# Stick attention's suffix sums with other product widths, and part of the low parts on VectorE

## The chip, the core and the metric

One NeuronCore of a Trainium2 chip runs the whole program. The metric is device time in microseconds (us) from launch to end; lower is better. Engines in the profile: PE is TensorE's products and PEld its weight loads, DVE is VectorE, ACT is ScalarE, POOL is GpSimd, SP is SyncE, which issues most DMAs.

## What is computed

Two transformer blocks follow each other on 512 tokens of width 1024. The first has gated linear attention, block attention, memory attention and a mixture of experts; the second has a gated linear recurrence, stick-breaking attention with 16 heads of 64, and an MLP. The change lies in the stick-breaking attention, which for each head is:

```python
z = jnp.einsum('bhqd,bhkd->bhqk', q_blk, k).astype(jnp.float32) * scale
causal = key_pos[None, :] < q_pos[:, None]
log_1m = jnp.where(causal, jax.nn.log_sigmoid(-z), 0.0)
suffix = lax.cumsum(log_1m, axis=3, reverse=True) - log_1m
att = jnp.where(causal, jnp.exp(jax.nn.log_sigmoid(z) + suffix), 0.0)
return jnp.einsum('bhqk,bhkd->bhqd', att.astype(v.dtype), v)
```

So each weight needs, beside its own score, the sum of `log_1m` over all later keys up to the query.

## The kernel before

All engines run programs written out by hand, in an order that `plan()` lists; semaphores join them. Activations lie transposed (features or keys on the partitions, tokens along the columns).

**Scores.** In the stage `stick` (branches at line 1430 on TensorE, 859 on GpSimd, about 2529 on VectorE) heads are worked in eight pairs p, an even head 2p and an odd head 2p + 1. The scores of a head stand in PSUM as keys by queries, by key block of 128; only the queries from the block on are kept. `SEG` gives the four blocks' places in one row of 1280 columns: block 0 has 512 queries at 0, block 1 384 at 512, block 3 128 at 896, block 2 256 at 1024. ScalarE (line 1556) makes log(1 + exp(-|z|)), VectorE adds max(z, 0) (`log_added`, line 2531) into `Lb`, 1280 columns.

**Suffix sums.** They are products on TensorE that add onto the scores in PSUM: a triangular matrix (`tri_r`, minus the sum over keys of the same block from the key on) and a matrix of -1 (`ones_r`, the sum over a whole later block). TensorE's one-pass 32-bit type (fp32r) rounds its operands, so every operand is split into a rounded high part and a low part, the rest; the products of both are added. `log_parts` (lines 2535 to 2539) makes on VectorE the high part `Lhigh` of `Lb`, then `Ltail`, which is block 2 for its first 128 queries and block 2 plus block 3 for the last 128, and its high part `Ltail_high`; GpSimd (lines 859 and 861) makes `Llow` (without block 3) and `Ltail_low` for every head but head 1, whose low parts VectorE makes (lines 2577 and 2578).

**Products of one head** (`summed_keys`, line 1463). `suffix` has three products with `tri_r` (512, 384 and 256 columns: blocks 0, 1 and 2) and one with `ones_r` that adds block 1 onto block 0 (384). `suffix_high` adds two products of 128 columns in full fp32 for block 3 (`C("negtri")`, `C("negones")`, the operand `Lb` itself) and two of 256 columns that add the tail onto blocks 0 and 1. `suffix_low` is `suffix` with the low parts and two tail products.

**Order.** Between the heads' sums TensorE works on `fill`: the projections `gl` and `ga` for the merge, one tile of 128 columns at a time, 24 products of 512 columns in three passes. Per pair TensorE does: the scores, the values of the pair before (`pair_values`, line 1506), fill 2p - 1, `suffix_high` of the even head, two passes of fill 2p, `suffix_low` of the even head, `suffix_high` and `suffix_low` of the odd head, the last pass of fill 2p. VectorE does per pair: values out (line 2557), log and parts of the even head, eviction of fill 2p - 1 (`fill_out`, line 2563), log and parts of the odd head, eviction of fill 2p. GpSimd does: the low parts of the even head, those of the odd head, then the low parts of two fills' weights (`weights_low`, line 851; ScalarE makes their high parts). A head's odd-numbered buffers are shared by all odd heads, the even-numbered by all even ones.

**Semaphores.** `sp_done` counts finished `Lhigh`, `tail_done` finished `Ltail_high`, `sp_low` GpSimd's low parts, `stick_set` constants and head 1's low parts, `tri_done` finished suffix sums, on which ScalarE's exponential waits. `link` makes VectorE wait for its own instruction's result.

## Time and profile before

| | us |
|---|---|
| runs, median (lowest to highest) | 1732.8 (1732.21 to 1733.33) |
| profiled execution | 1731.78 |
| its span, first to last instruction | 1729.8 |
| PE busy in the span | 1691.6 |
| VectorE, ScalarE, GpSimd busy | 695.9, 604.4, 580.1 |
| the stick stage | about 1018 to 1183 |

The page shows one execution. A line of a timeline merges instructions of one line and kind that follow each other on an engine, and its length runs to the last one's end; products on PE overlap, so the cost of a group of them is read from the distance between starts. In brackets stands the idle time of the engine before the instruction, and what ended it. Groups by line give the count, the busy time and the mean length of one.

### The profile page before, as it was taken

Reading aid. Unit: us, or ns where it says so; the run is one execution under the profiler, and the core shown is the slowest. Engines: PE = TensorE matmul, PEld = TensorE weight load, DVE = VectorE, ACT = ScalarE, POOL = GpSimd, SP = SyncE. Lnnn points to the kernel's source line nnn. Section 1 sums busy time; section 2 is a strip of 40 time slices with the busy share of each in tenths; the row PEclk is TensorE's granted clock in tenths of the full one; section 3 lists DMA queues with packets and bytes.
Section 4 is the critical chain, followed back from the end, with each engine's and each line's share of the span. In section 5 each row is a group of like instructions: output and inputs, shape, how many; then the busy total and the mean of one; then the engine's idle time right before and its main releaser. Section 6 shows DMA issues by size and latency. Waiting matters only on the chain.

```text
span 1729.8 us, 19935 instructions
## 1 busy us (share of the span) xinstructions
PE 1691.6 (98%) x8092; PEld 1172.6 (68%) x8092; DVE 695.9 (40%) x1119; ACT 604.4 (35%) x779; POOL 580.1 (34%) x280
## 2 busy tenths in 40 slices
PE   8999999999999999999999999999999999999998
PEld 5777765344434443437788877777788888888885
DVE  6766535333343333348651023333344421212145
ACT  5665435111000100024751255554333432323233
POOL 2331234122112202014334435554454443434342
PEclk9999999999999999999999999999999999999998
DMA  5221265899999999973212111112242222222301
GB/s 215 74 74 50 78 242 195 369 420 421 421 421 422 421 421 420 422 314 122 78 69 98 49 49 49 49 49 98 90 154 98 97 98 97 98 97 98 124 23 49
DMA packets 79068, 312.74 MB, mean 181 GB/s; under 512 B 3168, under 2 KB 6656, under 8 KB 54272
## 3 DMA queue, kind: packets, MB, share of 16 engines
q1 hardware_dynamic: 78416, 309.85, 46.0%
q8 instruction: 69, 1.13, 0.3%
q0 software_dynamic: 272, 1.05, 0.2%
q10 hardware_dynamic: 288, 0.52, 0.1%
q14 instruction: 23, 0.19, 0.0%
HBM read 307.22 MB, written 4.19 MB: 180 GB/s over the span
## 4 chain that ended last, share of the span: by engine, by line
PE 89%; DVE 6%; ACT 2%; issue 1%; POOL 1%; DMA 0%; POOLq 0%; SPq 0%; DVEq 0%; ACTq 0%
PE ps L928 44%; PE ps L1313 13%; PE ps L980 7%; PE ps L1337 7%; PE ps L1266 4%; PE ps L926 3%; PE ps L1463 2%; PE ps L1282 2%; PE ps L1283 1%; PE ps L1448 1%; PE ps L1506 1%; PE ps L1430 1%; DVE sb_xT L2406 1%; DVE sb_h_low L2124 1%; ACT sb_slot L1556 1%
## 5 line engine op out<-in xcount | busy, mean ns | idle before, releaser
L851 POOL TENSOR_TENSOR sb_w_parts<-sb_slot,sb_w_parts 128x2048 fp32r<-128x2048 f32 x59 | 274.8, 4659 | 379.1 <-ACT sb_w_parts L1556 379.1
L928 PE MATMUL ps<-sb_h_high,sb_w_parts 128*128 128x512 f32 x1120 | 268.3, 392 | 0.0
L928 PEld LDWEIGHTS ps<-sb_h_high,sb_w_parts 128*128 128x128 f32 x1120 | 210.1, 188 | 47.0 <-issue 3.1
L1556 ACT ACTIVATE sb_w_parts<-sb_slot 128x2048 fp32r<-128x2048 f32 x59 | 112.8, 1913 | 195.7 <-PE ps L928 186.8
L1313 PE MATMUL ps<-sb_slot,sb_hT 128*64 128x512 f32 x768 | 171.1, 594 | 0.0
L928 PE MATMUL ps<-sb_hidden_high,sb_w_parts 128*128 128x512 f32 x704 | 165.0, 389 | 0.0
L928 PEld LDWEIGHTS ps<-sb_hidden_high,sb_w_parts 128*128 128x128 f32 x704 | 132.1, 188 | 27.5
L815 POOL TENSOR_TENSOR sb_tile_parts<-sb_slot,sb_tile_parts 128x1024 fp32r<-128x1024 f32 x32 | 78.5, 2456 | 180.6 <-ACT sb_tile_parts L1556 180.6
L928 PE MATMUL ps<-sb_h_low,sb_w_parts 128*128 128x512 f32 x560 | 138.0, 389 | 0.0
L1313 PEld LDWEIGHTS ps<-sb_slot,sb_hT 128*64 128x64 f32 x768 | 53.5, 137 | 106.2 <-issue 106.2
L837 POOL TENSOR_SCALAR sb_chosen<-sb_cst,sb_small 128x256 fp32r<-128x256 f32 x28 | 25.3, 921 | 293.5 <-PE ps L1266 293.5
L928 PEld LDWEIGHTS ps<-sb_h_low,sb_w_parts 128*128 128x128 f32 x560 | 105.1, 188 | 21.9
L1556 ACT ACTIVATE sb_hT<-ps 128x512 f32<-128x512 f32 x50 | 29.9, 597 | 237.3 <-PE ps L1313 124.5
L2406 DVE TENSOR_TENSOR sb_xT<-ps,sb_xT 128x512 f32<-128x512 f32 x128 | 79.9, 682 | 57.1 <-PE ps L1283 57.1
L851 POOL TENSOR_TENSOR sb_tile_parts<-sb_slot,sb_tile_parts 128x1024 fp32r<-128x1024 f32 x32 | 78.0, 2442 | 69.4 <-ACT sb_tile_parts L1556 66.8
L1965 DVE TENSOR_TENSOR sb_xT<-ps,sb_xT 128x512 f32<-128x512 f32 x48 | 33.1, 691 | 163.4 <-PE ps L928 139.6
L928 PE MATMUL ps<-sb_h_high,sb_tile_parts 128*128 128x512 f32 x384 | 94.3, 397 | 0.1
L1556 ACT ACTIVATE sb_tile_parts<-sb_slot 128x1024 fp32r<-128x1024 f32 x64 | 67.7, 1059 | 71.2 <-PE ps L928 62.8
L980 PE MATMUL ps<-sb_h_high,sb_tile_parts 128*128 128x512 f32 x320 | 83.7, 413 | 8.9 <-ACT sb_h_high L1556 7.4
L1556 ACT ACTIVATE sb_slot<-ps 128x1280 f32<-128x1280 f32 (+5 forms) x79 | 58.9, 781 | 70.0 <-PE ps L1463 47.2
L928 PEld LDWEIGHTS ps<-sb_h_high,sb_tile_parts 128*128 128x128 f32 x384 | 70.8, 188 | 18.0 <-issue 1.4
L1556 ACT ACTIVATE sb_y_high<-ps 128x512 fp32r<-128x512 f32 x32 | 17.4, 595 | 180.6 <-PE ps L1337 180.6
(344 smaller groups left out, 2682.3 us busy)
## 6 DMA issues: line engine op xcount, KB each, us to landing
sb_slot<-w_up SPq DMA_DIRECT2D x24, 2048.0 KB, 14.7
sb_slot<-w_gate SPq DMA_DIRECT2D x24, 2048.0 KB, 14.6
sb_slot<-w_down SPq DMA_DIRECT2D x21, 2048.0 KB, 15.3
sb_slot<-w_in SPq DMA_DIRECT2D x14, 2048.0 KB, 7.9
sb_R<-w_down SPq DMA_DIRECT2D x11, 2048.0 KB, 15.2
sb_slot<-tiles SPq DMA_DIRECT2D x32, 512.0 KB, 3.4
sb_R<-w_gate SPq DMA_DIRECT2D x8, 2048.0 KB, 14.3
sb_R<-w_up SPq DMA_DIRECT2D x8, 2048.0 KB, 15.1
```

Of the source, the lines that this page charges most:

```text
L815: nc.gpsimd.tensor_tensor(w1_parts[g % 2][1], raw1[g % SLOTS1], w1_parts[g % 2][0].bitcast(F32), ALU.subtract).then_inc(w1_low, 1)
L851: nc.gpsimd.tensor_tensor(low, raw_part(g), high.bitcast(F32), ALU.subtract).then_inc(w_low, 1)
L926: ins = nc.tensor.matmul(o, h[:, k, t * P:(t + 1) * P], w[:, k % (KD // 2), :], start=first, stop=last)
L928: ins = nc.tensor.matmul(o, w[:, k, at:at + P], h[:, k, :], start=first, stop=last)
L980: ins = nc.tensor.matmul(o[:, 0:width], w[w_part][:, k, :], h[h_part][:, k, :], start=first and (w_part, h_part) == (0, 0) and k == ks[0], ...
L1266: ins = nc.tensor.matmul(o, h[:, t, k * P:(k + 1) * P], chosen[:, t, :], start=(t == 0 and part == 0), stop=(t == TT - 1 and part == 1))
L1282: nc.tensor.matmul(o, y_high[:, j * P:(j + 1) * P], sel[:, :], start=True, stop=False)
L1313: ins = nc.tensor.matmul(ps_[b * CAP:(b + 1) * CAP, bank0, :], xgT[:, k, at:at + CAP], w[:, b, kk * 512:(kk + 1) * 512], start=(k == 0), s ...
L1337: ins = nc.tensor.matmul(ps_[b * CAP:(b + 1) * CAP, 5 + col_, :], hidT[:, k, b * CAP:(b + 1) * CAP], w[:, b, kk * D + col_ * 512:kk * D + ...
L1463: return nc.tensor.matmul(ps_[:, 3 * (h % 2) + o // 512, o % 512:o % 512 + w_], stationary, L, start=False, stop=False, skip_group_check=True)
L1556: return nc.scalar.activation(dst, src, f, **kw)
L2406: v.tensor_tensor(xT[:, j, :], ps_[:, b, :], xT[:, j, :], ALU.add).then_inc(m_["add"], 1)
```

## The change

The two blocks 0 and 1, and then block 1 with block 3, are taken in wider products: `suffix` has three products with `tri_r` over columns 0 to 512, 512 to 1024 (blocks 1 and 3 together) and 1024 to 1280, and two with `ones_r` of 128 columns (block 1 onto block 0, block 3 onto block 2, each for the first queries alone). It is called for both parts, so the fp32 products of block 3 go and block 3 gets a low part. A new tile `Lsum` holds block 1 plus the tail, that is the sum of blocks 1 to 3, over the last 256 queries; `suffix_sums` adds the tail onto block 1 and `Lsum` onto block 0 with two products of 256 columns. `Lsum` and its parts lie in the place of constants that are no longer read and at the end of `w_parts`.

VectorE makes `Lsum` and `Lsum_high` for each head; for the odd head it also makes `Lsum_low`, `Ltail_low` and, but for head 1, columns 896 to 1280 of `Llow`. GpSimd makes for the even head all 1280 columns of `Llow`, then waits for the high parts and makes `Lsum_low` and `Ltail_low`; for the odd head it makes 896 columns of `Llow` alone. `tail_done` now counts five steps per pair (`tails`): `Lsum` made (GpSimd starts on this one), both high parts made, and for the odd head VectorE's low parts made. TensorE waits for the second before a head's `suffix_sums`, and for the third before the odd head's low sums, beside `sp_low`. VectorE waits for its own steps before it reads them.

```diff
--- before.py
+++ after.py
@@ -339,7 +339,9 @@
         with ExitStack() as third:
             F = third.enter_context(nc.sbuf_tensor("sb_F", [P, 1024], F32))
         F_parts = sb("F_parts", 1024, F32R)
-        cst = sb("cst", NCONST)
+        with ExitStack() as consts:
+            cst = consts.enter_context(nc.sbuf_tensor("sb_cst", [P, NCONST], F32))
+        sum_parts = sb("sum_parts", NCONST, F32R)
         prm = sb("prm", NGAIN)
         small = sb("small", 288)
         table_i = sb("table_i", 32, I32)
@@ -491,6 +493,10 @@
         Ltail = [view(F, 512 * i, 256) for i in range(2)]
         Ltail_low = [view(F_parts, 512 * i, 256) for i in range(2)]
         Ltail_high = [view(F_parts, 512 * i + 256, 256) for i in range(2)]
+        below = CONST["reset"][0]
+        Lsum = [view(cst, below + 256 * i, 256) for i in range(2)]
+        Lsum_low = [view(sum_parts, below + 256 * i, 256) for i in range(2)]
+        Lsum_high = [view(sum_parts, below + 512, 256), WP[:, 2 * PAN - 256:2 * PAN]]
         att = [view(slot[4], 1280 + 1280 * i, 1280) for i in range(2)]
         tri_r, ones_r = WP[:, 3840:3968], WP[:, 3968:4096]
         ident_b, bias_b = (small[:, 112 + 64 * i:176 + 64 * i].bitcast(BF16) for i in range(2))
@@ -551,6 +557,11 @@
         lam_exp, lam_done = sem("lam_exp"), sem("lam_done")
         yl_done = sem("yl_done")
         tail_done = sem("tail_done")
+
+        def tails(h, part):
+
+            return 5 * (h // 2) + 2 * (h % 2) + part
+
         z_done, sp_log, sp_done, sp_low, stick_set, tri_done, att_done, pv_done, pv_out = (
             sem(n) for n in ("z_done", "sp_log", "sp_done", "sp_low", "stick_set", "tri_done", "att_done", "pv_done", "pv_out"))
         merge_done = sem("merge_done")
@@ -854,11 +865,14 @@
                 if st[0] == "stick":
                     for p_ in range(KD):
                         for h in (2 * p_, 2 * p_ + 1) if p_ else (0,):
-                            pool.wait_ge(tail_done, h + 1)
-                            for c, w_ in ((0, 896), (1024, 256)):
-                                ins = nc.gpsimd.tensor_tensor(Llow[h % 2][:, c:c + w_], Lb[h % 2][:, c:c + w_],
-                                                              Lhigh[h % 2][:, c:c + w_].bitcast(F32), ALU.subtract)
-                            ins = nc.gpsimd.tensor_tensor(Ltail_low[h % 2], Ltail[h % 2], Ltail_high[h % 2].bitcast(F32), ALU.subtract)
+                            pool.wait_ge(tail_done, tails(h, 1))
+                            w_ = 896 if h % 2 else 1280
+                            ins = nc.gpsimd.tensor_tensor(Llow[h % 2][:, 0:w_], Lb[h % 2][:, 0:w_], Lhigh[h % 2][:, 0:w_].bitcast(F32),
+                                                          ALU.subtract)
+                            if h % 2 == 0:
+                                pool.wait_ge(tail_done, tails(h, 2))
+                                nc.gpsimd.tensor_tensor(Lsum_low[0], Lsum[0], Lsum_high[0].bitcast(F32), ALU.subtract)
+                                ins = nc.gpsimd.tensor_tensor(Ltail_low[0], Ltail[0], Ltail_high[0].bitcast(F32), ALU.subtract)
                             ins.then_inc(sp_low, 1)
                         if not p_:
                             pool.wait_ge(stick_set, 3)
@@ -1457,40 +1471,38 @@
                         scores(0)
                         continue
 
-                    def summed_keys(h, jt, at, w_, stationary, L):
-
-                        o = SEG[jt][0] + at
-                        return nc.tensor.matmul(ps_[:, 3 * (h % 2) + o // 512, o % 512:o % 512 + w_], stationary, L,
+                    def onto(h, at, w_, stationary, L):
+
+                        return nc.tensor.matmul(ps_[:, 3 * (h % 2) + at // 512, at % 512:at % 512 + w_], stationary, L,
                                                 start=False, stop=False, skip_group_check=True)
 
                     def suffix(h, L):
 
-                        for jt in range(3):
-                            c, w_ = SEG[jt]
-                            ins = summed_keys(h, jt, 0, w_, tri_r, L[h % 2][:, c:c + w_])
-                        c, w_ = SEG[1]
-                        return summed_keys(h, 0, P, w_, ones_r, L[h % 2][:, c:c + w_])
+                        for at, w_ in ((0, 512), (512, 512), (1024, 256)):
+                            onto(h, at, w_, tri_r, L[h % 2][:, at:at + w_])
+                        onto(h, P, P, ones_r, L[h % 2][:, SEG[1][0]:SEG[1][0] + P])
+                        onto(h, SEG[2][0] + P, P, ones_r, L[h % 2][:, SEG[3][0]:SEG[3][0] + P])
+
+                    def suffix_sums(h, tail, total):
+
+                        onto(h, SEG[1][0] + P, 2 * P, ones_r, tail[h % 2])
+                        return onto(h, 2 * P, 2 * P, ones_r, total[h % 2])
 
                     def suffix_high(h):
                         pe.wait_ge(sp_done, h + 1)
                         suffix(h, Lhigh)
-                        c, w_ = SEG[3]
-                        last = Lb[h % 2][:, c:c + w_]
-                        summed_keys(h, 3, 0, P, C("negtri"), last)
-                        summed_keys(h, 2, P, P, C("negones"), last)
-                        pe.wait_ge(tail_done, h + 1)
-                        for jt in range(2):
-                            summed_keys(h, jt, (2 - jt) * P, 2 * P, ones_r, Ltail_high[h % 2])
+                        pe.wait_ge(tail_done, tails(h, 2))
+                        suffix_sums(h, Ltail_high, Lsum_high)
 
                     def suffix_low(h):
                         if h == 1:
                             pe.wait_ge(stick_set, 3)
                         else:
                             pe.wait_ge(sp_low, max(h, 1))
+                        if h % 2:
+                            pe.wait_ge(tail_done, tails(h, 3))
                         suffix(h, Llow)
-                        for jt in range(2):
-                            ins = summed_keys(h, jt, (2 - jt) * P, 2 * P, ones_r, Ltail_low[h % 2])
-                        ins.then_inc(tri_done, 1)
+                        suffix_sums(h, Ltail_low, Lsum_low).then_inc(tri_done, 1)
 
                     def pair_values(p):
 
@@ -2536,7 +2548,19 @@
                         (c2, _), (c3, _) = SEG[2:4]
                         v.tensor_copy(Ltail[h % 2][:, 0:P], Lb[h % 2][:, c2:c2 + P])
                         link(v.tensor_tensor(Ltail[h % 2][:, P:2 * P], Lb[h % 2][:, c2 + P:c2 + 2 * P], Lb[h % 2][:, c3:c3 + P], ALU.add))
-                        v.tensor_copy(Ltail_high[h % 2], Ltail[h % 2]).then_inc(tail_done, 1)
+                        (c1, _) = SEG[1]
+                        v.tensor_tensor(Lsum[h % 2], Lb[h % 2][:, c1 + P:c1 + 3 * P], Ltail[h % 2], ALU.add).then_inc(tail_done, 1)
+                        v.tensor_copy(Ltail_high[h % 2], Ltail[h % 2])
+                        dve.wait_ge(tail_done, tails(h, 1))
+                        v.tensor_copy(Lsum_high[h % 2], Lsum[h % 2]).then_inc(tail_done, 1)
+                        if h % 2:
+                            dve.wait_ge(tail_done, tails(h, 2))
+                            v.tensor_tensor(Lsum_low[1], Lsum[1], Lsum_high[1].bitcast(F32), ALU.subtract)
+                            ins = v.tensor_tensor(Ltail_low[1], Ltail[1], Ltail_high[1].bitcast(F32), ALU.subtract)
+                            if h > 1:
+                                ins = v.tensor_tensor(Llow[1][:, 896:1280], Lb[1][:, 896:1280], Lhigh[1][:, 896:1280].bitcast(F32),
+                                                      ALU.subtract)
+                            ins.then_inc(tail_done, 1)
 
                     if kind == "stick_scores":
                         for dst, name in ((ident_b, "ident"), (bias_b, "stickbias")):
@@ -2572,10 +2596,7 @@
                         log_parts(2 * p + 1)
                         if not p:
                             dve.wait_ge(sp_done, 2)
-                            dve.wait_ge(tail_done, 2)
-                            for c, w_ in ((0, 896), (1024, 256)):
-                                v.tensor_tensor(Llow[1][:, c:c + w_], Lb[1][:, c:c + w_], Lhigh[1][:, c:c + w_].bitcast(F32), ALU.subtract)
-                            v.tensor_tensor(Ltail_low[1], Ltail[1], Ltail_high[1].bitcast(F32), ALU.subtract).then_inc(stick_set, 1)
+                            v.tensor_tensor(Llow[1], Lb[1], Lhigh[1].bitcast(F32), ALU.subtract).then_inc(stick_set, 1)
                         fill_out(2 * p)
                     values_out(KD - 1)
                     fill_out(len(FILLS) - 1)
```

## Rows read from the trace of the kernel before

**Rows 1.** The page, part 1: TensorE's busy time, share of the span, instructions.

```profile
PE 1691.6 (98%) x8092; PEld 1172.6 (68%) x8092; DVE 695.9 (40%) x1119; ACT 604.4 (35%) x779; POOL 580.1 (34%) x280
```

**Rows 2.** Window, stick stage: PE, PEld, DVE, ACT, POOL busy (instructions); clock; DMA.

```profile
1018.00:1183.00 165.00, 164.22 (x920) 126.18 (x919) 62.35 (x104) 95.06 (x82) 91.08 (x61) 1.00 0.14 50
```

**Rows 3.** Timeline, TensorE, one pair of heads: start, length, engine, line, operation, tiles, count.

```profile
1060.21 0.85 PE L1463 MATMUL ps<-sb_w_parts 128*128 128x512 f32 x4
...
1061.58 3.89 PE L928 MATMUL ps<-sb_h_high,sb_tile_parts 128*128 128x512 f32 x16
...
1065.31 0.85 PE L1463 MATMUL ps<-sb_w_parts 128*128 128x512 f32 x4
...
1066.24 0.88 PE L1463 MATMUL ps<-sb_w_parts 128*128 128x512 f32 x4
...
1067.68 0.97 PE L1463 MATMUL ps<-sb_w_parts 128*128 128x512 f32 x4
...
1068.72 2.03 PE L928 MATMUL ps<-sb_h_low,sb_tile_parts 128*128 128x512 f32 x8
```

**Rows 4.** Timeline of the same pair, VectorE and GpSimd; idle time before in brackets.

```profile
1058.79 0.29 DVE L2539 CAST sb_F_parts<-sb_F 128x256 fp32r<-128x256 f32 x1
...
1059.16 2.82 POOL L859 TENSOR_TENSOR sb_w_parts<-sb_slot,sb_w_parts 128x896 fp32r<-128x896 f32 x2 [6.21 <-DVE sb_F_parts L2539]
...
1060.41 0.69 DVE L2563 TENSOR_TENSOR sb_R<-ps,sb_cst 128x512 f32<-128x512 f32 x1 [1.33 <-PE ps L928]
...
1061.02 1.48 DVE L2531 SCALAR_TENSOR_TENSOR sb_slot<-ps,sb_slot 128x1280 f32<-128x1280 f32 x1
...
1062.54 0.83 DVE L2535 CAST sb_w_parts<-sb_slot 128x1280 fp32r<-128x1280 f32 x1
...
1063.74 0.29 DVE L2539 CAST sb_F_parts<-sb_F 128x256 fp32r<-128x256 f32 x1
1064.11 2.82 POOL L859 TENSOR_TENSOR sb_w_parts<-sb_slot,sb_w_parts 128x896 fp32r<-128x896 f32 x2 [1.42 <-DVE sb_F_parts L2539]
...
1066.90 0.73 POOL L861 TENSOR_TENSOR sb_F_parts<-sb_F,sb_F_parts 128x256 fp32r<-128x256 f32 x1
...
1067.58 2.39 POOL L851 TENSOR_TENSOR sb_tile_parts<-sb_slot,sb_tile_parts 128x1024 fp32r<-128x1024 f32 x1
```

**Rows 5.** Timeline, TensorE, first layer: products of one moving column.

```profile
197.01 1.84 PE L1188 MATMUL ps<-sb_cst,sb_slot 128*128 128x1 f32 x16
```

**Rows 6.** Groups by shape in the stage: count, busy time, mean ns of one, idle before.

```profile
L859 POOL TENSOR_TENSOR sb_w_parts<-sb_slot,sb_w_parts 128x896 fp32r<-128x896 f32 x15 | 31.9, 2128 | 70.3 <-DVE sb_F_parts L2539 70.3
L859 POOL TENSOR_TENSOR sb_w_parts<-sb_slot,sb_w_parts 128x256 fp32r<-128x256 f32 x15 | 11.1, 738 | 0.0
...
L2577 DVE TENSOR_TENSOR sb_w_parts<-sb_slot,sb_w_parts 128x896 fp32r<-128x896 f32 x1 | 1.1, 1092 | 0.1
L2577 DVE TENSOR_TENSOR sb_w_parts<-sb_slot,sb_w_parts 128x256 fp32r<-128x256 f32 x1 | 0.4, 418 | 0.0
```

**Rows 7.** Timeline of pair 0, VectorE and GpSimd.

```profile
1020.81 0.99 DVE L2535 CAST sb_w_parts<-sb_slot 128x1280 fp32r<-128x1280 f32 x1
...
1021.07 1.31 POOL L861 TENSOR_TENSOR sb_F_parts<-sb_F,sb_F_parts 128x256 fp32r<-128x256 f32 x1
...
1021.72 0.74 DVE L2537 COPY sb_F<-sb_slot 128x128 f32<-128x128 f32 x1
```

**Rows 8.** Timeline after the stage, VectorE and GpSimd.

```profile
1186.91 3.50 DVE L1982 TENSOR_TENSOR sb_w_parts<-sb_R,sb_w_parts 128x512 fp32r<-128x512 f32 x2
...
1186.90 2.96 POOL L851 TENSOR_TENSOR sb_tile_parts<-sb_slot,sb_tile_parts 128x1024 fp32r<-128x1024 f32 x1 [5.71 <-ACT sb_tile_parts L1556]
```

**Rows 9.** The same VectorE line by itself: ns min/median/max, first and last start, form.

```profile
L1982 DVE TENSOR_TENSOR sb_w_parts<-sb_R,sb_w_parts x5: 679/681/2900, 1186.3 to 1190.9; 128x512 fp32r<-128x512 f32 x5
```

**Rows 10.** Timeline of pair 0, VectorE and TensorE.

```profile
1017.86 0.29 DVE L2539 CAST sb_F_parts<-sb_F 128x256 fp32r<-128x256 f32 x1
...
1024.91 0.98 PE L1463 MATMUL ps<-sb_w_parts 128*128 128x512 f32 x4
```

## The prediction

> **What bounds the kernel now.** I read the page first: TensorE (PE) is busy for 98% of the span [rows 1]. Then a window over the stick-attention stage, where all edits lie: PE is busy 164.2 of 165 us at the full granted clock, VectorE, ScalarE and GpSimd 62, 95 and 91 us [rows 2]. So time lost or won by PE in this stage is lost or won by the kernel, unless another engine makes PE wait. Then the timeline of one steady pair of heads (p = 2; pairs 1 to 7 look alike, pair 0 is made up differently). On PE [rows 3]: high sums of the even head from 1060.21, sixteen fill products from 1061.58, low sums of the even head from 1065.31, high sums of the odd head from 1066.24, low sums of the odd head from 1067.68, the rest of the fill from 1068.72. A group's cost is the distance to the next start: 1.37 us for the even high sums, 0.93 for the even low ones, and 1.44 and 1.04 for the odd head's, so about 0.18 us of waiting hides in the odd head. The other two engines show for what [rows 4]: VectorE evicts a fill (1060.41), adds the odd head's logs (1061.02), rounds them (1062.54), rounds the tail (1063.74, to 1064.03); GpSimd starts 0.08 us later and ends the odd head's low parts at 1067.63, and PE starts on them at 1067.68. **So two chains meet there**: PE's own work, and the chain fill eviction, VectorE, GpSimd, which starts where PE's even high sums start. They are level today; whichever the change lengthens past the other sets the pair.
>
> **The change on PE.** Per part of a head there are now seven products over 2048 columns, two of them 128 wide. Before: eight in the high part, of which two fp32 ones 128 wide, and six in the low part. The unhindered low part prices a column: 0.93 us / 2048 = 0.45 ns; the same columns plus the fp32 pair cost 1.37, so an fp32 product of 128 columns costs 0.22. No row has a fp32r product 128 wide. From below it costs its columns, 0.06 us; from above the fp32 one's 0.22. I take 0.11: sixteen products of a single column against 128 stationary columns take 1.84 us, the last one's drain included, so at most 0.115 each [rows 5]; a full set of weights takes about that long however few columns follow. A part then costs 1792 x 0.45 ns + 2 x 0.11 = 1.03, two parts 2.06 against 2.30: 0.23 less per head, 3.7 us over 16 heads (7 less by the low price, 3.4 more by the high one; even at 0.17). PE would come to the odd low sums at 1060.21 + 1.03 + 3.73 + 1.03 + 1.03 = 1067.03.
>
> **The change on VectorE and GpSimd.** Counted alone it fits. Prices [rows 6]: a GpSimd subtraction 2.13 us at 896 columns and 0.74 at 256, so 2.17 ns a column and 2.96 at 1280; a VectorE one 1.09 and 0.42, so 0.55 at 384 and 1.50 at 1280. VectorE gains per head an add (0.42) and a cast (0.29 as at 1063.74), and per odd head subtractions of 256, 256 and 384 columns; GpSimd gives up 512 columns of the odd head and takes 384 more on the even one. The new adds of the even head lie in VectorE's idle time before 1060.41 (1.3 us).
>
> **But they do not run beside each other.** In pair 0 [rows 7] VectorE's cast came at 1020.81 into a GpSimd subtraction and took 0.99 (0.83 alone, [rows 4]); GpSimd's next instruction took 1.31 (0.74 alone) and ended after the cast; VectorE's copy of 128 columns, next in line, took 0.74, to just after GpSimd's end. Later a VectorE subtraction that takes 0.68 took 2.90 [rows 9]: begun at 1187.51, it ended at 1190.41, 0.55 after the GpSimd one beside it [rows 8]. So whole instructions take turns, and one that waits goes ahead of the next in line on the other side. Work that VectorE reads from PSUM is not held: the log add at 1061.02 took 1.48 while GpSimd worked [rows 4]. Today the casts end before GpSimd is released, so in pairs 1 to 7 next to nothing collides. The change releases GpSimd before the casts and puts three VectorE subtractions beside it. On the clock of the pair, with turns taken:
> - Even head: the new add replaces the cast at 1058.79 and ends at 1059.21; two casts follow. GpSimd starts at 1059.29, is held by them to 1059.55, and ends its 1280 columns at 1062.5. The sums' and tail's low parts (0.74 each) follow, behind a wait for the second cast, with the odd head's work and the fill's weights queued behind that.
> - Odd head: the cast at 1062.54 meets GpSimd in the sums' low part (to 1063.2) and ends at 1063.9; GpSimd's tail part goes next, to 1064.5; the copy behind it ends at 1064.6, the add at 1064.8, the new add at 1065.25 (1064.16 without the collision).
> - GpSimd's 896 columns: start 1065.33, behind the casts 1065.5, to 1067.65. VectorE's wait for its own cast is met at 1065.65, but the first subtraction gets its turn at 1067.65 and ends at 1067.9 (a held instruction ends some 0.14 sooner than its full length after the other's end, as 0.55 against 0.68 above).
> - Now the turn is GpSimd's: the weights' low part of the next fill is queued right behind and starts without idle time, as at 1067.58 today (2.39, [rows 4]): to 1070.25. Only then do the other two subtractions run (0.28 and 0.47): 1071.0. If GpSimd went first at 1067.65, the end would be the same.
> - PE starts the odd low sums at 1071.05 instead of 1067.68: 3.4 us later. The new waits before the high parts' sums cost nothing (even: met at 1059.65, wanted at 1061.0; odd: 1065.65, wanted at 1066.8). The next fill eviction behind VectorE's subtractions waits for PE anyway. PE's saving ahead of that point goes into the wait; behind it only 1.03 against 1.04 counts (-0.1 to +0.2 by the bounds of the narrow product).
>
> Pair 0 goes another way [rows 10]: the new add starts at 1017.86, GpSimd holds the turn from 1018.6 to 1021.55, and the casts of the two stationary matrices come behind it and behind the sums' low part: 1022.4. Then 1.48 + 0.83 + 0.37 + 0.42 for the odd head's adds and cast, 0.42 for two casts, 0.76 for two subtractions and 1.50 for the whole low part: 1028.25 against 1024.91, 3.35 us.
>
> **Sum**: 7 x 3.37 + 3.35 = 26.9 us on the profiled execution of 1731.8 (span 1729.8 and 2.0 around it), so 1758.7; that execution lies 1.0 under the median of the runs, 1732.8, so 1759.5.
>
> One rule speaks on who goes first. The second VectorE subtraction at 1186.91 began 0.01 us after GpSimd's instruction and still went ahead of it (GpSimd took 2.96 instead of 2.39) [rows 8]; the second cast here would begin 0.05 after GpSimd, so I let it go ahead. The Trainium skill, SBUF — State Buffer, section "SBUF: two separate sides", says that whichever of the two starts first gets the shared ports for the whole instruction and the other fully blocks; the rows agree on the whole instruction, not on the order, and by the rule's order GpSimd goes first and rival 1 holds.
>
> **Rivals.**
> 1. GpSimd goes ahead of the second cast. Even head: GpSimd ends at 1062.35, the cast at 1062.5, the sums' high part waits on PE from 1061.0 to 1062.6, the fill eviction comes 2.0 us late, and the odd chain 0.9 us later than above: 4.3 per pair, 7 x 4.3 + 3.4 = 33.5, 1766.5. For it: GpSimd waiting at 1021.07 won over the copy [rows 7]. Against it: the pair at 1186.9.
> 2. VectorE's three subtractions run on without giving up the turn: 1067.9 + 0.34 + 0.47 = 1068.7, 1.1 per pair and 3.4 for pair 0, +11, 1744. Against it: the copy at 1021.72 and the subtraction at 1187.51 [rows 8], both next in line and both held.
> 3. **Faster**: instructions of these sizes do not hold one another. Place: the odd low parts. VectorE's are ready at 1066.0 and GpSimd's at 1066.4, before PE's 1067.03; it decides as soon as the last of them comes by 1067.7. PE then sets the pair: -3.7 and -1.3 (7 x 0.18 of waiting) = -5.0, so 1728; with the narrow product's bounds 1724.5 to 1735, the upper end if a narrow fp32r product costs like fp32. For it: 0.42 against 0.74 us for 256 columns, and both engines half idle. The Trainium skill, GPSIMD Engine Reference, section "Key points", has VectorE about twice as fast at elementwise work, by which the move pays; the rows agree, 1.8 times at 256 columns. Against it: every row of [rows 7 to 9].
>
> **How the numbers follow.** Forecast 0.48, rival 1 0.22, rival 2 0.13, rival 3 0.17. The range takes in the first three with their bounds: 1740 to 1769. About 0.2% (3.5 us) is what a measurement can tell from no change. Rival 3 is faster by more than that at the middle and low price of the narrow product (0.12) and else within it (0.05); the rest is slower, 0.83.
>
> **What would show it.** Right: the odd low sums starting 10.8 us after the even high ones (7.5 now), VectorE subtractions at the odd head of which one ends soon after GpSimd's 896 columns and the next only after the fill's weights; PE idle before the odd low sums with VectorE as releaser. Rival 1: a second cast of some 3 us and PE waiting within the even high sums. Rival 3: subtractions of 0.42 and 0.55 beside a busy GpSimd, and PE without gaps. The narrow products' start distances show 0.06, 0.11 or 0.22. Wrong above all if the turns are granted otherwise than in the few rows on which I rest them.

## The result, and the profile after

The changed kernel takes 1776.28 us (median of 6 runs, 1774.46 to 1779.44) where the kernel before takes 1732.28 (6 runs, 1731.81 to 1733.33): 1.0254 times as long, interval 1.0243 to 1.0265, or 44.0 us more. The forecast was 27 us more, so the direction held and the size did not. The profiled execution took 1776.23 us, with a span of 1774.4 against 1729.8: the 44.6 us lie in the span.

The head of its page, beside [rows 1]:

```profile
span 1774.4 us, 19917 instructions
...
PE 1704.1 (96%) x8060; PEld 1178.7 (66%) x8060; DVE 761.7 (43%) x1172; ACT 604.2 (34%) x779; POOL 576.0 (32%) x266
```

PE is busy for 12.5 us more, though it has fewer products to run, and idle for 32 more. VectorE is busy for 66 us more, where the added work by the prices of [rows 4, 6] is some 22 us: 0.71 for each head and 1.39 for each odd one. Which engine ends PE's waits is told by the waits of PE in the stretch from 1010 to 1230 us (line that waits, engine, tile and line waited for: us in all, times, longest):

```profile
PE ps L1476 <- DVE sb_w_parts L2561: 19.1, 7, 2.7
PE ps L1476 <- DVE sb_sum_parts L2555: 9.1, 7, 1.3
PE ps L1476 <- DVE sb_w_parts L2599: 1.7, 1, 1.7
PE ps L1476 <- DVE sb_w_parts L2574: 1.5, 1, 1.5
```

Two waits come in each of pairs 1 to 7: 2.7 us before the odd low sums, where the forecast had its one wait (its working gives 1071.05 - 1067.03 = 4.0 us there), and 1.3 us inside the even high sums, as rival 1 had it. The other two rows are pair 0's. A window of one pair, from its even high sums to the next pair's, with two stretches of it (busy us and count of each engine, then the granted clock of PE):

```profile
1069.61:1096.75 27.14, 23.02 (x117) 17.15 (x116) 16.82 (x21) 12.23 (x10) 11.19 (x7) 0.94 0.24 77
...
1081.22:1085.05 3.83, 3.83 (x12) 3.21 (x13) 0.00 (x0) 1.24 (x1) 0.00 (x0) 0.55 0.84 267
1085.06:1096.75 11.69, 11.69 (x68) 7.96 (x67) 5.46 (x9) 8.70 (x7) 3.27 (x2) 1.00 0.23 90
```

The pair takes 27.14 us; it took 21.37 before. And something stands here that no step of the prediction had: in the stretch behind the long wait the granted clock is 0.55, so PE runs nearly all of it at the lower of its two levels (1.2 GHz), and at 1.00 (2.4 GHz) again behind it. [rows 2] have 1.00 throughout. The timeline of the pair shows both things together; it answers to [rows 3] and [rows 4]:

```profile
1068.52 0.29 DVE L2553 CAST sb_F_parts<-sb_F 128x256 fp32r<-128x256 f32 x1
1068.68 2.93 POOL L870 TENSOR_TENSOR sb_w_parts<-sb_slot,sb_w_parts 128x1280 fp32r<-128x1280 f32 x1 [6.33 <-DVE sb_cst L2552]
1068.72 3.04 DVE L2555 CAST sb_sum_parts<-sb_cst 128x256 fp32r<-128x256 f32 x1
1069.61 0.92 PE L1476 MATMUL ps<-sb_w_parts 128*128 128x512 f32 x5
...
1071.68 0.68 DVE L2587 TENSOR_TENSOR sb_R<-ps,sb_cst 128x512 f32<-128x512 f32 x1
...
1071.81 0.39 PE L1476 MATMUL ps<-sb_F_parts,sb_w_parts 128*128 128x256 f32 x1 [1.29 <-DVE sb_sum_parts L2555]
...
1075.49 2.13 POOL L870 TENSOR_TENSOR sb_w_parts<-sb_slot,sb_w_parts 128x896 fp32r<-128x896 f32 x1 [2.22 <-DVE sb_cst L2552]
1075.53 2.24 DVE L2555 CAST sb_w_parts<-sb_cst 128x256 fp32r<-128x256 f32 x1
1076.25 0.90 PE L1476 MATMUL ps<-sb_w_parts 128*128 128x512 f32 x5
...
1077.28 0.92 PE L1476 MATMUL ps<-sb_w_parts 128*128 128x512 f32 x5
...
1077.58 2.41 POOL L862 TENSOR_TENSOR sb_tile_parts<-sb_slot,sb_tile_parts 128x1024 fp32r<-128x1024 f32 x1
1077.81 2.46 DVE L2558 TENSOR_TENSOR sb_sum_parts<-sb_cst,sb_w_parts 128x256 fp32r<-128x256 f32 x1
...
1080.53 0.54 DVE L2561 TENSOR_TENSOR sb_w_parts<-sb_slot,sb_w_parts 128x384 fp32r<-128x384 f32 x1
1081.22 1.55 PE L1476 MATMUL ps<-sb_w_parts 128*128 128x512 f32 x5 [2.73 <-DVE sb_w_parts L2561]
...
1083.10 2.81 PE L942 MATMUL ps<-sb_h_low,sb_tile_parts 128*128 128x512 f32 x8
...
1085.84 0.70 PE L1462 MATMUL ps<-sb_R 64*128 64x512 f32 x2
```

The reader is to see four things:

- **Even head.** The tail's cast at 1068.52 takes 0.29. GpSimd starts at 1068.68, the cast of `Lsum`, as large as the tail's, 0.04 us later, and that one takes 3.04: it ends only after GpSimd's 1280 columns. PE's sums wait for it from within 1069.61 to 1071.81, and VectorE's eviction behind it starts at 1071.68.
- **Odd head.** The same at 1075.49 and 1075.53: GpSimd first, the cast 2.24 us long.
- **The next turn is GpSimd's.** The weights' low part starts at 1077.58, and VectorE's first subtraction, 256 columns, takes 2.46 beside it. The last one ends at 1081.07, and PE starts at 1081.22, 11.6 us after the even high sums (forecast 10.8, before 7.5).
- **Slow products.** Unhindered, a part costs 1.03 us (1076.25 to 1077.28). The odd low sums cost 1.88 (1081.22 to 1083.10) and the rest of the fill 2.74 instead of 1.96.

### The profile page after: what moved, and what is told of

It is laid out like the page before. It is cut to its first block, busy times and chain, and to the rows that moved or that the text cites. A ratio compares the mean times of both kernels' runs of the same rounds, so it can differ in the third digit from the quotient of the medians.

```text
span 1774.4 us, 19917 instructions
## 1 busy us (share of the span) xinstructions
PE 1704.1 (96%) x8060; PEld 1178.7 (66%) x8060; DVE 761.7 (43%) x1172; ACT 604.2 (34%) x779; POOL 576.0 (32%) x266
## 3 DMA queue, kind: packets, MB, share of 16 engines
q8 instruction: 68, 1.11, 0.3%
## 4 chain that ended last, share of the span: by engine, by line
PE 81%; DVE 12%; ACT 4%; issue 2%; POOL 1%; DMA 0%; POOLq 0%; SPq 0%; DVEq 0%; ACTq 0%
PE ps L942 40%; PE ps L1327 13%; PE ps L994 7%; PE ps L1351 6%; PE ps L1280 4%; PE ps L940 2%; ACT sb_slot L1568 2%; PE ps L1296 1%; DVE sb_slot L2543 1%; PE ps L1297 1%; DVE sb_sum_parts L2555 1%; PE ps L1462 1%; DVE sb_sum_parts L2558 1%; DVE sb_w_parts L2555 1%; PE ps L1476 1%
## 5 line engine op out<-in xcount | busy, mean ns | idle before, releaser
L942 PEld LDWEIGHTS ps<-sb_h_high,sb_tile_parts 128*128 128x128 f32 x384 | 70.8, 187 | 20.1 <-DVE sb_R L2587 2.1
L994 PEld LDWEIGHTS ps<-sb_h_high,sb_tile_parts 128*128 128x128 f32 x320 | 60.7, 194 | 26.7 <-issue 8.4
```

Of the source, the lines that this page charges most:

```text
L942: ins = nc.tensor.matmul(o, w[:, k, at:at + P], h[:, k, :], start=first, stop=last)
L994: ins = nc.tensor.matmul(o[:, 0:width], w[w_part][:, k, :], h[h_part][:, k, :], start=first and (w_part, h_part) == (0, 0) and k == ks[0], ...
```

## Experiments

What was to be told apart: whether the GpSimd instructions named above make the waits, whether the lower clock is a cost of its own, and what the two halves of the change, products and moves, cost each. The edits are shown by their main lines; lines that follow from them (counts of semaphores, waits of PE) are left out. Behind each time stands its ratio to the kernel before, with the 95% interval in brackets.

**1. The fill's weights behind VectorE's subtractions.** In pairs 1 to 7 GpSimd waits for the odd head's low parts before it goes on to the weights.

```diff
@@ pool, stick @@
                         if not p_:
                             pool.wait_ge(stick_set, 3)
+                        else:
+                            pool.wait_ge(tail_done, tails(2 * p_ + 1, 3))
```

> The changed kernel, but GpSimd begins the next fill's weights only when VectorE's three subtractions of the odd head are done. Theory T (VectorE's and GpSimd's SBUF instructions take turns, and the weights take the turn between VectorE's first and second subtraction): the first subtraction still ends just after GpSimd's 896 columns, the other two follow in 0.34 and 0.47 us, PE's odd low sums start 2.1 us sooner and PE's wait there falls from 2.7 to about 0.7 us. If PE's clock then stays at its high level, another 1.6 us per pair come back: 7 x 3.7, about 1750 us; if it still falls, 1761. Rival V (VectorE simply has too much work in a row, whatever GpSimd does): the subtractions stay as long as they are, 1776.

Measured: 1752.19 us, 1.0113 [1.0096, 1.0130]: 24.1 us of the 44.0 are gone. Waits of PE in this kernel, 1010 to 1230 us:

```profile
PE ps L1478 <- DVE sb_sum_parts L2557: 9.1, 7, 1.3
PE ps L1478 <- DVE sb_w_parts L2563: 4.7, 7, 0.7
```

Its timeline of the odd head:

```profile
1073.77 2.24 DVE L2557 CAST sb_w_parts<-sb_cst 128x256 fp32r<-128x256 f32 x1
1076.04 0.42 DVE L2560 TENSOR_TENSOR sb_sum_parts<-sb_cst,sb_w_parts 128x256 fp32r<-128x256 f32 x1
1076.38 0.42 DVE L2561 TENSOR_TENSOR sb_F_parts<-sb_F,sb_F_parts 128x256 fp32r<-128x256 f32 x1
1076.72 0.55 DVE L2563 TENSOR_TENSOR sb_w_parts<-sb_slot,sb_w_parts 128x384 fp32r<-128x384 f32 x1
```

The subtraction that took 2.46 takes 0.42 once GpSimd is silent, the wait falls from 2.7 to 0.7, and the 1.3 us at the even head stay, as nothing was done to them. The waits are 14.4 us shorter, the kernel 24.1: the rest went with the clock, since after 0.7 us of waiting the odd low sums and the fill run at full speed (granted clock 1.00 from 1077.41 to 1080.48).

**2. GpSimd released behind the casts, as before the change.**

```diff
@@ pool, stick @@
-                            pool.wait_ge(tail_done, tails(h, 1))
+                            pool.wait_ge(tail_done, tails(h, 2))
```

> The changed kernel, but GpSimd is released by the second cast of the high parts, not by the sum before them. Theory T: the cast of the sum's high part falls from some 3 to 0.29 us on the even head and PE's wait inside the even high sums (1.3 us) goes; the fill eviction comes 1.9 us sooner, but the odd head's cast and copy then meet GpSimd's sum and tail parts, and the last subtraction still waits for the weights, so the odd low sums start about 11.3 us after the even high sums instead of 11.6: the wait moves to the odd head, 1772 to 1776 us. Rival V: no cast is held by GpSimd, so nothing changes, 1776 us, with the casts as long as before.

Measured: 1776.41 us, 1.0253 [1.0236, 1.0270], no gain at all. Waits of PE, then the odd head's timeline (VectorE, GpSimd):

```profile
PE ps L1476 <- DVE sb_w_parts L2561: 27.2, 7, 3.9
PE ps L1476 <- POOL sb_F_parts L875: 2.5, 1, 2.5
```

```profile
1075.70 0.42 DVE L2558 TENSOR_TENSOR sb_sum_parts<-sb_cst,sb_w_parts 128x256 fp32r<-128x256 f32 x1
1076.04 2.32 DVE L2559 TENSOR_TENSOR sb_F_parts<-sb_F,sb_F_parts 128x256 fp32r<-128x256 f32 x1
1078.29 2.69 DVE L2561 TENSOR_TENSOR sb_w_parts<-sb_slot,sb_w_parts 128x384 fp32r<-128x384 f32 x1
...
1075.74 2.34 POOL L870 TENSOR_TENSOR sb_w_parts<-sb_slot,sb_w_parts 128x896 fp32r<-128x896 f32 x1 [1.09 <-DVE sb_w_parts L2555]
1078.05 2.52 POOL L862 TENSOR_TENSOR sb_tile_parts<-sb_slot,sb_tile_parts 128x1024 fp32r<-128x1024 f32 x1
```

The even head's wait is gone and the odd head's has grown by nearly as much, 8.1 us against 9.1; what is left went to a mean clock of 0.983. This is close to what the prediction had for the odd head, casts ahead of GpSimd and the last subtraction behind the weights: the first subtraction, begun 0.04 us before GpSimd, takes 0.42; the second is held by the 896 columns, the third by the weights. Taking one of two collisions away only moves the work to the other.

**3. No GpSimd instruction beside the odd head's subtractions.** Both edits above, and VectorE makes all of the odd head's low parts.

```diff
@@ pool, stick (with the edits of 1 and 2) @@
-                        for h in (2 * p_, 2 * p_ + 1) if p_ else (0,):
+                        for h in (2 * p_,):
@@ log_parts @@
                             if h > 1:
-                                ins = v.tensor_tensor(Llow[1][:, 896:1280], Lb[1][:, 896:1280], Lhigh[1][:, 896:1280].bitcast(F32),
-                                                      ALU.subtract)
+                                ins = v.tensor_tensor(Llow[1], Lb[1], Lhigh[1].bitcast(F32), ALU.subtract)
```

> The changed kernel, but VectorE makes all 1280 columns of the odd head's low part, GpSimd makes none of the odd head and starts the weights only after VectorE, and GpSimd is released after the casts. VectorE has 0.94 us more per pair than in the changed kernel. Theory T: without turns the odd low sums start about 7.8 us after the even high ones (7.5 in the kernel before, 11.6 in the changed one): +0.3 per pair and some 3 for pair 0, 1737 us (1735 to 1743). Rival V (too much work on VectorE): slower than the changed kernel by the work added, 1783 us.

Measured: 1737.61 us, 1.0033 [1.0022, 1.0043]. Waits of PE:

```profile
PE ps L1478 <- DVE sb_w_parts L2563: 4.8, 7, 0.7
PE ps L1478 <- POOL sb_F_parts L875: 2.5, 1, 2.5
```

VectorE now has 896 columns more to do than in the changed kernel, and the kernel is 38.7 us faster. So it was not the amount of VectorE's work that cost, but the GpSimd instructions beside it.

**4. PE kept busy in both waits.** Five and eleven products of 512 columns, which nobody reads, stand ahead of the two waits of pairs 1 to 7. VectorE and GpSimd do as in the changed kernel.

```diff
@@ suffix_high @@
                         suffix(h, Lhigh)
+                        if h % 2 == 0:
+                            idle(h, 5)
                         pe.wait_ge(tail_done, tails(h, 2))
@@ suffix_low @@
+                        if h % 2:
+                            idle(h, 11)
```

> The changed kernel with products whose results nobody reads ahead of PE's two waits in pairs 1 to 7: 5 of 512 columns in the even high sums, 11 before the odd low sums, which fill 1.1 and 2.5 us of the 1.3 and 2.7 us that PE waits. Theory C (after the wait PE's clock stands at its lower level and the odd low sums and the rest of the fill run at half speed, which costs 1.7 us per pair): the waits for the other engines stay where they are, but the products behind them take 0.23 instead of 0.43 us, 7 x 1.7 = 12 us less, 1764. Rival S (they are slow for another reason, an operand or a port): 1776 us or, by the added products, a little more.

Measured: 1765.73 us, 1.0195 [1.0178, 1.0212]: 10.5 us less than the changed kernel with 112 products more. Timeline of PE:

```profile
1077.53 2.67 PE L1496 MATMUL ps<-sb_h_high 128*128 128x512 f32 x11
1080.43 0.99 PE L1476 MATMUL ps<-sb_w_parts 128*128 128x512 f32 x5 [0.23 <-DVE sb_w_parts L2572]
...
1081.54 2.03 PE L942 MATMUL ps<-sb_h_low,sb_tile_parts 128*128 128x512 f32 x8
```

Two windows over the same stretch; the third number from the end is the granted clock of PE:

```profile
1077.50:1081.40 3.90, 3.67 (x19) 2.83 (x18) 2.78 (x3) 0.41 (x1) 1.70 (x1) 1.00 0.24 46
1081.40:1085.00 3.60, 3.60 (x19) 2.34 (x19) 0.69 (x1) 2.30 (x2) 0.20 (x1) 1.00 1.05 403
```

The odd low sums cost 1.11 us (1080.43 to 1081.54) instead of 1.88, at a granted clock of 1.00 instead of 0.55, and a pair takes 25.65 us instead of 27.14. VectorE is no earlier: PE starts the odd low sums 11.67 us after the even high ones, against 11.61. So the clock is a cost of its own, about 10.4 us over seven pairs, and the rest of a pair's loss, 25.65 - 21.37 = 4.28, is what the waits cost: rival 1's figure was 4.3.

**5. The products alone.** GpSimd makes the low parts of every head but head 1, `Lsum`'s too, and starts behind the casts.

```diff
@@ pool, stick @@
-                            pool.wait_ge(tail_done, tails(h, 1))
-                            w_ = 896 if h % 2 else 1280
+                            pool.wait_ge(tail_done, tails(h, 2))
+                            w_ = 1280
...
-                            if h % 2 == 0:
-                                pool.wait_ge(tail_done, tails(h, 2))
-                                nc.gpsimd.tensor_tensor(Lsum_low[0], Lsum[0], Lsum_high[0].bitcast(F32), ALU.subtract)
-                                ins = nc.gpsimd.tensor_tensor(Ltail_low[0], Ltail[0], Ltail_high[0].bitcast(F32), ALU.subtract)
+                            nc.gpsimd.tensor_tensor(Lsum_low[h % 2], Lsum[h % 2], Lsum_high[h % 2].bitcast(F32), ALU.subtract)
+                            ins = nc.gpsimd.tensor_tensor(Ltail_low[h % 2], Ltail[h % 2], Ltail_high[h % 2].bitcast(F32), ALU.subtract)
```

> The new products without the new split: VectorE makes the sum and the two casts for each head, GpSimd makes every low part (1280, 256 and 256 columns, but for head 1) and is released after the casts. Theory T: nothing of VectorE is held on the odd head, but GpSimd's odd chain is 2.96 + 0.7 + 0.7 us after the casts, so the odd low sums start about 10 us after the even high ones (7.5 before), PE waits 3.2 us and its clock falls: 7 x 4.2 + 3, 1765 us. If the products decided (0.23 us less per head on PE): 1728. The products themselves should cost 1.03 us a part, without waits.

Measured: 1757.56 us, 1.0135 [1.0119, 1.0151], 7 us below what was expected. The waits of PE have one cause of weight:

```profile
PE ps L1474 <- POOL sb_F_parts L873: 22.4, 8, 2.9
```

So the wider products do not pay with GpSimd making the low parts either: with 384 columns more per head (block 3 and `Lsum`) behind one add and one cast more, it makes PE wait 2.8 us per pair. The missing 7 us are mostly the clock's: the expectation had put its 1.7 us into all seven pairs. The timeline of PE in pairs 3 and 4:

```profile
1104.36 1.75 PE L1474 MATMUL ps<-sb_w_parts 128*128 128x512 f32 x5 [2.82 <-POOL sb_F_parts L873]
...
1106.44 2.53 PE L940 MATMUL ps<-sb_h_low,sb_tile_parts 128*128 128x512 f32 x8
...
1129.69 1.02 PE L1474 MATMUL ps<-sb_w_parts 128*128 128x512 f32 x5 [2.82 <-POOL sb_F_parts L873]
...
1130.84 2.03 PE L940 MATMUL ps<-sb_h_low,sb_tile_parts 128*128 128x512 f32 x8
```

After the same wait of 2.82 us the odd low sums cost 2.08 us in the one pair and 1.15 in the next (granted clock 0.65 from 1104.36 to 1108.90, 1.00 from 1129.69 to 1132.80). Pairs 1 to 3 take 25.4, 26.4 and 25.4 us, pairs 4 to 6 23.9 each, which is 2.5 more than before, the wait's share of what was expected.

**6. The moves alone.** The products of before; VectorE makes for the odd head `Ltail_low` and 256 columns of `Llow`, and GpSimd starts ahead of the tail's cast.

```diff
@@ pool, stick @@
-                            pool.wait_ge(tail_done, h + 1)
-                            for c, w_ in ((0, 896), (1024, 256)):
+                            pool.wait_ge(tail_done, tails(h, 1))
+                            for c, w_ in ((0, 896),) if h % 2 else ((0, 896), (1024, 256)):
@@ log_parts @@
+                        dve.sem_inc(tail_done, 1)
                         v.tensor_copy(Ltail_high[h % 2], Ltail[h % 2]).then_inc(tail_done, 1)
+                        if h % 2:
+                            dve.wait_ge(tail_done, tails(h, 2))
+                            ins = v.tensor_tensor(Ltail_low[1], Ltail[1], Ltail_high[1].bitcast(F32), ALU.subtract)
+                            if h > 1:
+                                ins = v.tensor_tensor(Llow[1][:, 1024:1280], Lb[1][:, 1024:1280], Lhigh[1][:, 1024:1280].bitcast(F32), ALU.subtract)
```

> The products of the kernel before with the new split: GpSimd is released before the cast of the tail, makes 896 columns of the odd head, and VectorE makes the tail's low part and columns 1024 to 1280 of the odd head's low part beside it. Theory T: the cast of the tail still goes first, but the tail's subtraction ends with GpSimd's 896 columns and the other only after the weights, so the odd low sums start 1.4 us later than before: 1742 us (1732 if the clock and the wait in place hide it, 1750 if the clock falls). Rival (the split pays, VectorE being quicker and idle): both subtractions in 0.42 us at once, the odd head no longer waits for GpSimd, 1731 us.

Measured: 1748.83 us, 1.0090 [1.0075, 1.0106]. Waits of PE:

```profile
PE ps L1470 <- DVE sb_w_parts L2554: 11.4, 7, 1.6
```

Its timeline of the odd head, VectorE's cast of the tail and GpSimd:

```profile
1069.96 2.27 DVE L2549 CAST sb_F_parts<-sb_F 128x256 fp32r<-128x256 f32 x1
...
1069.95 2.13 POOL L864 TENSOR_TENSOR sb_w_parts<-sb_slot,sb_w_parts 128x896 fp32r<-128x896 f32 x1 [2.04 <-DVEq L2548]
```

The moves alone lose 16 us where 10 were expected with the clock held, and it does hold: the granted clock is 1.00 in every one of pairs 1 to 7, after 1.6 us of waiting. What the expectation had wrong is again who goes first. The tail's cast was to go ahead of GpSimd; it took 2.27 us beside it, at both heads, though the two start within 0.01 us of each other. A pair takes 23.44 us, 2.07 more than before and not 1.4, and pair 0 takes 1.6 more. Experiments 5 and 6 both lose, so either half of the change is enough for a loss; each lengthens the chain of casts and low parts that was level with PE before.

**7. VectorE makes all of the odd head's low parts, with the products of before.** GpSimd makes the even head's, starts behind the casts, and makes the fill's weights when VectorE has done.

```diff
@@ pool, stick @@
-                        for h in (2 * p_, 2 * p_ + 1) if p_ else (0,):
-                            pool.wait_ge(tail_done, h + 1)
+                        h = 2 * p_
+                        pool.wait_ge(tail_done, tails(h, 1))
...
+                        pool.wait_ge(tail_done, tails(h + 1, 2))
@@ log_parts @@
+                        if h % 2:
+                            dve.wait_ge(sp_done, h + 1)
+                            dve.wait_ge(tail_done, tails(h, 1))
+                            v.tensor_tensor(Ltail_low[1], Ltail[1], Ltail_high[1].bitcast(F32), ALU.subtract)
+                            for c, w_ in LOWS:
+                                ins = v.tensor_tensor(Llow[1][:, c:c + w_], Lb[1][:, c:c + w_], Lhigh[1][:, c:c + w_].bitcast(F32), ALU.subtract)
+                            ins.then_inc(tail_done, 1)
```

> The products of the kernel before; VectorE makes all low parts of every odd head by itself, right after its casts, GpSimd only those of the even heads, and GpSimd starts the weights after VectorE's last subtraction. Theory T: the odd head's low parts are ready about 6 us after the even high sums begin instead of 7.4, so PE no longer waits 0.18 us per pair: 1731 us. Rival V (VectorE has too much in a row): slower than before, by up to the 2 us per pair that it takes on, 1746 us.

Measured: 1731.71 us against 1732.56, 0.9994 [0.9985, 1.0003]: no difference that can be told. More subtractions were moved to VectorE than by the change, and they cost nothing where no GpSimd instruction stands beside them. PE no longer waits in pairs 1 to 7, and a pair takes 21.25 us instead of 21.37, close to the 0.18 of waiting that [rows 3] were read to hide.

**8. The same with wider products, but without `Lsum`.** To experiment 7 come the three `tri_r` products and the narrow `ones_r` ones for both parts; block 1 goes onto block 0 with 384 columns, as before.

```diff
@@ suffix @@
-                        for jt in range(3):
-                            c, w_ = SEG[jt]
-                            ins = summed_keys(h, jt, 0, w_, tri_r, L[h % 2][:, c:c + w_])
+                        for c, w_ in ((0, 512), (512, 512), (1024, 256)):
+                            nc.tensor.matmul(ps_[:, 3 * (h % 2) + c // 512, 0:w_], tri_r, L[h % 2][:, c:c + w_], start=False, stop=False,
+                                             skip_group_check=True)
+                        c, w_ = SEG[3]
+                        summed_keys(h, 2, P, w_, ones_r, L[h % 2][:, c:c + w_])
@@ suffix_high @@
-                        summed_keys(h, 3, 0, P, C("negtri"), last)
-                        summed_keys(h, 2, P, P, C("negones"), last)
```

> The kernel odd_on_vector with wider products but without the new sum: three triangular products of 512, 512 and 256 columns, one of 384 and one of 128 with the matrix of minus ones, two tail products of 256, for both parts; no fp32 products. A part costs PE some 1.10 us, 0.09 less per head than before. Theory T: 1.5 us less on PE over 16 heads and no wait on the odd head: 1729.5 us (1728 to 1731), under both kernels. Rival: the products gain nothing because the odd chain sets the pair, 1731 to 1732.

Measured: 1730.79 us, 0.9989 [0.9980, 0.9998]. Its timeline of PE, the odd low sums:

```profile
1067.46 0.73 PE L1472 MATMUL ps<-sb_w_parts 128*128 128x512 f32 x3
1068.03 0.45 PE L1466 MATMUL ps<-sb_w_parts 128*128 128x128 f32 x2
1068.32 0.40 PE L1466 MATMUL ps<-sb_F_parts,sb_w_parts 128*128 128x256 f32 x2
1068.56 2.03 PE L931 MATMUL ps<-sb_h_low,sb_tile_parts 128*128 128x512 f32 x8
```

A part costs 1.10 us (1067.46 to 1068.56), two parts 2.20 against 2.30, and a pair 20.97. (In the second line one product has 128 columns and one 384.) It is the fastest kernel here, by 1.8 us or 0.1%; that is below the 0.2% that the prediction set as what can be told, and the interval ends just short of no change. It is the pair, 20.97 against experiment 7's 21.25, and not the time, that speaks for the products' gain.

## Why the prediction missed the size

**The bound and the chain: right.** PE and the chain of VectorE and GpSimd met at the odd low sums, and the change lengthened the chain. Experiments 5 and 6 show each half of it doing so.

**Turn-taking: right, and the main cause.** A cast of 0.29 us took 3.04 and 2.24, a subtraction of 0.42 took 2.46, each beside one GpSimd instruction; experiment 1 gives the subtraction 0.42 and the kernel 24 us back by keeping GpSimd silent. Rivals 2 and 3, in which PE would wait less than 2 us or not at all, are out. The Trainium skill, GPSIMD Engine Reference, section "Key points", has VectorE about twice as fast; the trace agrees for 256 columns alone (0.42 against 0.73), and beside GpSimd the figure is 2.46.

**Who goes first at the second cast: wrong.** The forecast let the cast go ahead, by one pair of instructions at 1186.9 [rows 8], and gave that order 0.48. At the even heads of all eight pairs GpSimd went ahead; the cast began 0.04 us behind it. That is rival 1, with its places as foretold: some 3 us of cast, PE waiting inside the even high sums, the eviction 1.9 us late. It was to cost 4.3 per pair, and experiment 4 measures 4.28. Against 3.37 that is 0.9 per pair, 6.4 us in all. The Trainium skill, SBUF — State Buffer, section "SBUF: two separate sides", has the pair of ports go to whichever of the two starts first, for the whole instruction: by that the cast goes second, and the trace agrees, with 3.04 us. In experiment 6 GpSimd went first with the starts level to 0.01 us, in experiment 2 VectorE with 0.04 us in hand. What made the subtraction at 1186.91 go ahead is not settled by any run here.

**What waiting costs PE: the step that failed.** The working of the pair took PE's wait alone (3.4 us later) and priced all that follows it at full speed ("behind it only 1.03 against 1.04 counts"). After the 2.7 us the odd low sums took 1.88 us and the rest of the fill 2.74, at a granted clock of 0.55. Experiment 4, with the waits left and PE kept busy, takes 10.5 us off. No rival had this term, so rival 1's 1766.5 is 10 short as well; it is close to experiment 4's 1765.7, where the term is taken away.

**Pair 0: the sum close, the steps not.** It was to lose 3.35 us. The odd low sums start at 1026.96 instead of 1024.91; as the pair's own scores start 0.48 us earlier in this trace, that is 2.53 later within the pair. The working had the casts of the two stationary matrices behind GpSimd's low part of the sums; they went ahead of it, at 1020.89 against 1021.05. Then the odd low sums and the fill take 4.58 us to the next scores instead of 3.02, by the clock again (granted 0.64 from 1026.96 to 1031.54). From its scores to the next pair's it takes 23.99 against 19.90, 4.1 more.

**The sum as measured.** Waits 7 x 4.28 = 30.0, clock 7 x 1.49 = 10.4, pair 0 4.1: 44.5 of the span's 44.6. The forecast's sum is 17.6 short of that: 6.4 by the order at the second cast, 10.4 by the clock, 0.8 in pair 0. (Its last step, 1.0 onto 1758.7, gives 1759.7 and not 1759.5; nothing hangs on it.)

**The narrow products: right in the sum, not in the parts.** A part was priced at 1.03 and costs 1.03. But the two products of 128 columns do not take 0.11 each: in pair 2 the products of 128 columns start at 1076.82 and 1076.88 and those of 256 behind them at 1076.99 and 1077.16, and the next part at 1077.28. So the distances are 0.06 and 0.11, then 0.17 for the 256 columns behind them where 256 columns elsewhere take 0.12, and part of the extra time comes behind the narrow products. Nothing of the gain shows in the changed kernel, as PE waits there.

## What to carry to other kernels

Before work is split between VectorE and GpSimd, lay the two timelines over each other: an instruction of 0.3 us that starts just behind a GpSimd one of 2 to 3 us costs the whole of that, and so does all that is queued behind it. Moving work to the faster of the two cost nothing here only with the other silent beside it, and even then the time gained cannot be told (experiment 7 against the change). And where a forecast ends in a TensorE that waits some microseconds, ask what its clock does behind the wait: here that was a quarter of the loss, and products that nobody reads were worth 10 us.

## What the runs showed of the hardware that was not expected

- The granted clock stood at the lower level behind waits of 2.7 and 3.9 us in pairs 1 to 7 of the changed kernel and of experiment 2, and not in those of experiments 1 and 6, with 1.3, 0.7 and 1.6 us. But in the changed kernel's pair 0 it did so behind 1.7 us (0.64 from 1026.96 to 1031.54), and in experiment 5 the same wait of 2.82 us was followed by the lower level in pair 3 and by the full one in pair 4. So the length of the wait alone does not decide it; what else does stays open.
- In the changed kernel, where every pair is alike, the slow stretch moved from pair to pair: the five first products of the odd low sums take 1.68 us in pair 1 and 0.99 in pair 7, the rest of the fill 2.69 and 3.53, where experiment 4 has 0.99 and 2.03.
- Two narrow one-pass products in a row, of 128 columns each, took 0.06 and 0.11 us to the next start, and the product behind them 0.05 more than elsewhere. So together they added 0.22.
